# Queries 4 to 7 of layer 1 projected between the steps of attention, and the last LayerNorm's statistics issued earlier

### What is the reference?

```python
z = x @ w_in                                  # 2048 -> 3584: q 1024, k 256, v 256, gb, gc, h, pin 512 each
q, k, v, gb, gc, h, pin = jnp.split(z, idx, -1)
a = _swa_prompt(q, k, v, bias_by_dist, sinks) # window 128, 16 q heads, 4 kv heads of 64
c = gb * _dwconv3(concat([conv_prev, gc * h]), conv_w)
pm = _pool_mix(concat([pool_prev, pin]), pos0, pool_w, pool_scale)
mix = jnp.concatenate([a, c, pm], -1) @ w_o
x = _ln(DEEPNORM_ALPHA * x + mix, ln1_g, ln1_b)
hc = _dwconv3(concat([ffn_prev, x @ w_up]), ffn_conv_w)
g, val = jnp.split(hc, 2, -1)
f = (jax.nn.silu(g) * val) @ w_down
x = _ln(DEEPNORM_ALPHA * x + f, ln2_g, ln2_b)
```

### Which lines change?

Layer 1 now does what layer 0 did: it starts with four q tiles per group (slabs 0 and 1), then K and V (slabs 4 and 5), and projects q tiles 4 to 7 (slabs 2 and 3) in 12 tiles at the start of the attention stage; the number of tiles over which attention is spread becomes 60 in place of 48. The order of the slabs follows. A `flush()` ahead of group 1 issues what is still deferred, in layer 1 the last statistics of layer 0's second LayerNorm (before, they came behind the fifth tile). In layer 0 the order of work stays as it was.

```diff
-        for i in ([0, 1, 4, 5, 2, 3] if l == 0 else [0, 1, 2, 3, 4, 5]) + [13, 6, 7, 8, 12, 9, 10, 11]:
+        for i in (0, 1, 4, 5, 2, 3, 13, 6, 7, 8, 12, 9, 10, 11):
             out.append((("in", l, i), [d.w_in[l, i, h] for h in range(2)], 8, 256))
...
-        nfirst = 2 if l == 0 else 4
-        qs = [get(("in", l, i)) for i in range(nfirst)]
+        qs = [get(("in", l, i)) for i in range(2)]
         for gi in range(3):
             if gi == 1:
+                flush()
                 while len(side) > 1:
                     side_step()
             if gi == 2:
                 drain()
                 ctr["ring"] = 4
-            for i in range(nfirst):
+            for i in range(2):
                 q_tiles(l, qs[i], (2 * i, 2 * i + 1), gi)
                 if gi == 2:
                     release()
...
         nun = 2 * len(range(R0, NP, 128)) * 4 + 14
-        ctr["ratio"] = nun / (0.85 * ((12 if l == 0 else 0) + 36 + 12))
+        ctr["ratio"] = nun / (0.85 * (12 + 36 + 12))
...
+        for i in (2, 3):
+            sl = get(("in", l, i))
+            for gi in range(3):
+                q_tiles(l, sl, (2 * i, 2 * i + 1), gi)
+            release()
         if l == 0:
-            for i in (2, 3):
-                sl = get(("in", l, i))
-                for gi in range(3):
-                    q_tiles(l, sl, (2 * i, 2 * i + 1), gi)
-                release()
             step("lna")
```

### Where does the old version spend its time?

The page is one execution under the profiler, slowest core; times in us unless marked ns, Lnnn a source line. Parts: engine busy times, 40 slices in busy tenths (PEclk is TensorE's granted clock), DMA queues, the critical chain, the costliest instruction groups (busy, mean ns, idle before and its releaser), DMA issues.

```text
span 2813.1 us, 51507 instructions; the slowest of 8 cores (2806.9 to 2813.1 us)
## 1 busy us (share of the span) xinstructions
PE 2719.1 (97%) x18484; PEld 1737.0 (62%) x18484; DVE 1454.5 (52%) x3254; ACT 925.9 (33%) x2005; POOL 515.2 (18%) x779
## 2 busy tenths in 40 slices
PE   6999999999999999999998989999999999999994
PEld 4655666666666666666665556666666666666663
DVE  0375467563555355435615744765535544563456
ACT  1565056330232033113635730643203311330236
POOL 2221063000000000001723101710000000001025
PEclk9999999999999999999999999999999999999997
DMA  9513824434443533344473255334444334434425
GB/s 159 110 31 68 201 45 80 79 77 86 76 76 58 94 70 65 67 87 76 84 199 51 46 144 109 61 76 75 81 89 76 61 68 84 76 66 73 89 47 126
DMA packets 84337, 238.02 MB, mean 85 GB/s; under 512 B 9288, under 2 KB 30032, under 8 KB 83536
## 3 DMA queue, kind: packets, MB, share of 16 engines
q0 software_dynamic: 61136, 190.23, 38.9%
q1 hardware_dynamic: 22944, 44.41, 5.4%
HBM read 405.99 MB, written 21.27 MB: 152 GB/s over the span
## 4 chain that ended last, share of the span: by engine, by line
PE 90%; DVE 2%; issue 2%; ACT 2%; DMA 2%; POOL 1%; DVEq 0%; POOLq 0%; ACTq 0%; SPq 0%
PE ps L740 56%; PE ps L797 22%; PE ps L776 4%; PE ps L785 4%; PE ps L755 1%; DMA X<-xg 1%; PE ps L909 1%; PE ps L834 1%; PE ps L815 1%; PE ps L859 1%; DMA slab<-w_in 0%; DMA vpo<-scr 0%; PE ps L865 0%; DVE xT L1313 0%; ACT xT L1033 0%
## 5 line engine op out<-in xcount | busy, mean ns | idle before, releaser
L740 PE MATMUL ps<-X,slab 128*128 128x386 bf16 (+3 forms) x10944 | 1680.5, 315 | 27.6 <-DMA slab<-w_in 12.6
L740 PEld LDWEIGHTS ps<-X,slab 128*128 128x128 bf16 x10944 | 1058.9, 97 | 631.8 <-issue 55.8
L797 PE MATMUL ps<-H,slab 128*128 128x384 bf16 (+1 forms) x4224 | 647.5, 313 | 0.0
L976 ACT ACTIVATE scr<-ps,fcw_s 128x384 f32<-128x384 f32 (+1 forms) x528 | 291.7, 554 | 1060.7 <-PE ps L740 1058.2
L797 PEld LDWEIGHTS ps<-H,slab 128*128 128x128 bf16 x4224 | 411.1, 97 | 223.6 <-issue 1.1
L1248 DVE SCALAR_TENSOR_TENSOR scr<-ps,fcw_s,scr 128x384 f32<-128x384 f32 (+1 forms) x528 | 308.3, 584 | 357.8 <-ACT scr L976 351.2
L1251 DVE SCALAR_TENSOR_TENSOR scr<-ps,fcw_s,scr 128x384 f32<-128x384 f32 (+1 forms) x528 | 309.0, 585 | 58.4 <-DVE scr L1248 4.6
L1384 POOL DMA_DIRECT2D slab<-w_up x88 | 47.2, 536 | 910.0 <-PE ps L740 678.3
L1258 DVE TENSOR_TENSOR H<-scr 128x384 bf16<-128x384 f32 (+1 forms) x264 | 141.8, 537 | 93.2 <-ACT scr L994 63.5
L1004 ACT ACTIVATE scr<-xT 128x384 bf16<-128x384 f32 (+1 forms) x192 | 94.0, 495 | 209.2 <-DVE xT L1207 82.4
L1430 POOL TENSOR_TENSOR H<-H,xT 128x384 f32<-128x384 f32 (+1 forms) x168 | 146.9, 874 | 40.5 <-DVE xT L1226 11.9
(11 more groups left out here) (183 smaller groups left out, 1573.7 us busy)
## 6 DMA issues: line engine op xcount, KB each, us to landing
slab<-w_up POOLq DMA_DIRECT2D x176, 512.0 KB, 7.0
slab<-w_dn POOLq DMA_DIRECT2D x96, 384.0 KB, 5.8
slab<-w_in POOLq DMA_DIRECT2D x56, 512.0 KB, 11.1
slab<-w_o POOLq DMA_DIRECT2D x32, 512.0 KB, 7.7
xT<-xr SPq DMA_DIRECT2D x16, 531.0 KB, 14.1
xT<-spill SPq DMA_DIRECT2D x16, 531.0 KB, 11.0
slab<-w_dl POOLq DMA_DIRECT2D x16, 512.0 KB, 7.5
spill<-xT SPq DMA_DIRECT2D x2, 3072.0 KB, 19.9
```

What stands on the lines that cost most here:

```text
L740: mm = e.matmul(PSB[s.bank][:, 0:n], lhsT=core.weights(s.slab, k, s.mcol * 128, 128), rhs=core.X(k, s.lo, s.hi), start=(k == 0), stop=(k = ...
L797: mm = e.matmul(PSB[s.bank][:, 0:n], lhsT=core.weights(s.slab, i, s.mcol * 128, 128), rhs=core.H(c, s.lo, s.hi), start=(i == 0), stop=(i = ...
L976: e.activation(out=M.scr[s.buf][:, 0:m], in_=PSB[s.bank][:, 0:m], func=AF.Copy, scale=core.fcw(l, PR0[s.b] + s.j + s.t * NPAIR, 0)).then_i ...
```

### What were the times without the change?

| what | value |
|---|---|
| time, median of 3 runs | 2815.65 us (2814.37 to 2815.93) |
| the profiled execution | 2814.66 us, span of its slowest core (core 0) 2813.1 us |
| spans of even cores 0, 2, 4, 6 | 2813.1, 2808.4, 2812.7, 2810.4 us |
| spans of odd cores 1, 3, 5, 7 | 2807.5, 2806.9, 2811.0, 2808.0 us |
| granted TensorE clock, mean | 0.990 to 0.992 on every core |
| TensorE (matmul), core 0 | 2719.1 us, 97% of the span |
| VectorE, ScalarE, GpSimd, core 0 | 52%, 33%, 18% |
| chain that ended last | 90% PE, 2% each DVE, ACT, DMA, issue |

### What did the forecast say?

TensorE was taken to bound the kernel. Attention gains (10 to 18 us even, about 10 odd) less losses at layer 1's start (10 to 11 even, 12 to 13 odd) gave about 2 us less: 2813 us, range 2804 to 2821.

### What happened to the run time?

New time over old: 0.9975, so close to no change.

The change made the kernel a little faster: 0.9975 of the time before (95% interval 0.9963 to 0.9987), that is about 7 us. Undisturbed runs took 2806.16 to 2809.44 us, and those of the kernel before beside them 2812.42 to 2815.93 us; some runs of both were disturbed by a lower clock on one half of the chip or both and are left out of every comparison here. The profiled execution took 2807.18 us.

The account below looks back on a forecast made before the run.

Parts of the forecast that it names:

- within 0.2%: Whole kernel: time within 0.2% of before, chance 0.55; faster by more than that 0.32, slower 0.13.
- The sum: Whole kernel: about -8 us on core 0, 0 to -4 on other even cores, +2 on core 5; about 2 less.
- attention would gain: Layer 1's attention stage: moved tiles reduce waits and low clock; even cores gain 10 to 18 us, odd ones about 10.
- waits for slabs: Layer 1's start, core 5: 4.5 us of waits vanish, since slabs 2 and 3 are no longer needed there.
- layer 1's start would lose: Fewer tiles hide the end of the LayerNorm; an even core loses 10 to 11 us, an odd one 12 to 13.
- The two waits: Layer 1's start, TensorE waits for scaled chunks: group 1's first tile about 2 us, group 2 6 us.
- the 2 us that the forecast had put at half clock: Layer 1's start, even core: about 2 us lost at half clock behind the waits for scaled chunks.
- an odd core would now end last: Kernel's end: core 5, 2 us shorter than core 0 before, becomes 2 us longer and now ends last.
- the way to a slower result on odd cores: Odd cores' GpSimd sums come late for the earlier statistics, so they wait and stay at half clock longer: 2822 us.

### Why was the prediction right or wrong?

The forecast was 2813 us (2804 to 2821), 2 us less than before, most likely within 0.2%. Measured were about 2807 us, a ratio of 0.9975 (0.9963 to 0.9987): the right direction and inside the range, but the gain is 7 us, not 2. Within 0.2% was forecast as likeliest; the ratio lies outside of that, but its interval doesn't settle it.

The sum itself doesn't give 2 us. It put core 5, a span of 2811.0 us, 2 us later, which is 2813.0, and core 0 ended at 2813.1 before: the slowest core would have ended where the slowest had ended before. The 2813 us set the span of one core beside the kernel's time, which is 1.6 us longer (2814.66 for a span of 2813.1).

**That attention would gain, mostly on even cores: right.** Forecast were 10 to 18 us on even cores and about 10 us on odd ones. From layer 1's first V tile to its output projection the even cores took 17.5 us less in the mean, and the odd ones 4.8 us, the 12 moved tiles taken out. On core 0 16 us of waits in 200 went away, since the tiles now fill what attention leaves idle. The 10 us of the odd cores were 5.6 us read from a window of core 5 plus 4.5 us of waits for slabs, but that window held both of these waits, so they were counted twice. That the odd cores still gained 4.8 us in attention beside the waits for slabs is luck: the window began before attention and ended before it did.

**That layer 1's start would lose: right, and nearly in size.** Forecast were 10 to 11 us on even cores. Measured were 9.5 us. On odd cores 12 to 13 us were forecast less the slab waits that vanish, and 7.9 us net were measured. The two waits came as argued. On core 0 the first tile of group 1 waited 1.9 us at its fourteenth matmul for the last three chunks, and the first tile of group 2 went chunk by chunk behind 12 scalings (0.53 us each), with the clock at 0.50 behind it: the next tile took 3.9 us in place of 2.0, which is the 2 us that the forecast had put at half clock without a row.

**That an odd core would now end last, 2 us later than before: half right, and here the prediction failed.** An odd core does end last, and the odd cores' last statistics (TensorE's last matmuls) came 2.2 us later than before (2775.4 and 2773.2 us, mean of four). But the prediction added nothing for what follows, the last normalisation and the stores of the output. It took that tail for a constant of each core, and, like the page before, looked for time only where TensorE waits. The tail is no constant: from the last statistics to the core's end it fell from 35.2 to 28.3 us on the odd cores, and that is more than their whole gain of 4.6 us.

**The main cause of the measured outcome** is therefore in two steps. The new order takes 8.9 us off the even cores' computing (last statistics at 2774.3 us before, 2765.4 after), and an even core had been the longest. The odd cores, which computed no faster, had a tail 6.8 us shorter because the even cores' stores were out of the way; without that they would have held the kernel near its old time. Three runs show it. With the change on the even cores alone the kernel reached 0.9978 (0.9967 to 0.9989), as good as with the whole change, and the odd cores, with an unchanged program, took 2801.3 us in place of 2804.0 (means over runs side by side). Had they stayed, the longest of them (2806.1 us in the mean, against 2809.7 of the even cores before) would have held that gain to an estimated 3.6 us of the 6.2 (2811.3 to 2805.1). With the change on the odd cores alone the kernel stood at 1.0012 (0.9997 to 1.0027), and the odd cores took 2807.7 us in place of 2804.0, with a tail of 33.6 us. And in the kernel before, with nothing else changed but that the even cores left out the stores of their last two groups, the odd cores' tail was 23.2 us in place of 35.2, and four stores of 716 KB on one odd core landed in 3.7 us each (median) in place of 16.9; over runs side by side these odd cores ended 9.4 us earlier. That the stores share something is shown; the sizes read from traces (6.8 and 12 us) rest on one execution each, and the one of the kernel before had odd cores some 4 us above their mean beside these runs.

Had the odd cores' tail stayed at 35.2 us, they would have ended at 2775.4 + 35.2 = 2810.6 us in the mean, 2.3 us above the 2808.35 of before, which is the forecast of +2 us.

The Trainium skill, page "HBM Reference", section "Specifications (TRN2)", says that the two cores of a memory domain share its bandwidth. The sharing agrees with these runs, and neighbours as the sharers agree with the kernel before, where core 1 moved 282 GB/s beside a late core 0 while the other odd cores moved 183 to 208; no run isolates the pairs, or shows that it is the memory that they share. The page's figure of about 358 GB/s for each of two streaming cores isn't reached by these stores: from 2790 to 2800 us cores 4 and 5 moved 165 GB/s each in the kernel before, together about what core 5 moved alone when the even cores left their last stores out (319 GB/s).

**The earlier statistics** had no term of their own in the sum; they stood in it only as a wait of about 2 us in group 1's first tile, and as the way to a slower result on odd cores. With them put back behind the fifth tile, and all else of the change kept, layer 1's start took 2.0 us less on even cores and 3.1 us less on odd ones in the mean, and the kernel's ratio was 0.9970 (0.9959 to 0.9981), beside 0.9975 (0.9963 to 0.9987). The intervals overlap, so that this is shown for the stretch and not for the kernel.

### What carries over to other kernels?

Where several cores run side by side and each stores its output at the end, the end of one core isn't its own: look at GB/s and at the time from issue to landing in the tail, not at the DMA share, and ask which other cores store in the same microseconds. A change that speeds up one half of the cores can pay on the other half. Tiles that hide another engine's chain are to be priced at both places: the 12 tiles were worth 17.5 us in the attention of an even core and 9.5 us at the layer's start, where they had hidden the end of a LayerNorm.

### What did the runs show of the hardware that was not expected?

- Stores of output from both halves at once ran at 165 GB/s on core 5; with the even cores' last stores left out the same stores ran at 319 GB/s, at a DMA share of 1.08 and 0.87. A full share of busy DMA engines did not mean full throughput.
- The tail followed the distance between the halves: with the last statistics of the even cores 1.1 us later than, 0.5, 5.3, 7.9 and 10.0 us ahead of those of the odd ones, the odd cores' tail was 35.2, 33.6, 30.2, 28.3 and 28.3 us (means of four cores, one execution of each of five kernels).
- A tile whose matmuls came one by one, one every half microsecond with 0.24 us of idling before each, was followed by a granted clock of 0.50 from 1420 to 1425 us on core 0, and the next tile took 3.9 us where 2.0 is usual, although TensorE had never been idle for more than 0.8 us in that tile.
